# Stage boundaries by column halves: x updated and turned half by half in a transformer kernel

## The chip, the core and the metric

The kernel runs on one core of one Trainium2 chip. The time is device microseconds of one execution. Four compute engines matter: TensorE (PE, with its weight loads shown apart as PEld), VectorE (DVE), ScalarE (ACT) and GpSimd (POOL); SyncE (SP) issues the loads. Each engine takes its instructions strictly in the order in which they are written; semaphores tie the engines together.

## What is computed

Two layers of (gated feed-forward, mixer, gated feed-forward), then one block with a second mixer and 32 routed experts, on 256 tokens of width 1024 in float32:

```python
for l in range(DEPTH):                       # DEPTH = 2
    x = x + 0.5 * swiglu_ffn(rms_norm(x, ffn1_norm[l]), ffn1_w_gate[l], ffn1_w_up[l], ffn1_w_down[l])
    h = rms_norm(x, mix_norm[l])
    proj = h @ w_in[l]                       # retention and latent attention on the parts of proj
    ...
    x = x + jnp.concatenate([y_ret, y_mla], axis=-1) @ w_o[l]
    x = x + 0.5 * swiglu_ffn(rms_norm(x, ffn2_norm[l]), ffn2_w_gate[l], ffn2_w_up[l], ffn2_w_down[l])
...
x = x + merged @ w_out[l]                    # second mixer
x = x + hier_moe(rmsnorm(x, g_ffn[l]), ...)  # experts
```

`swiglu_ffn` is (silu(h Wg) * (h Wu)) Wd with 2816 inner columns, and `rms_norm` divides a row by the root of its mean square.

## The kernel before

**Stages.** The plan is ffn, mid, ffn, ffn, mid, ffn, mix2, and then the experts ("mid" is the mixer of the first block, "mix2" that of the second). PE works through the stages without a break of its own; between two stages lies a boundary, six of them among the seven stages of the plan. Boundaries are numbered here by the stage that begins: 1 and 4 are ffn to mid, 2 and 5 mid to ffn, 3 is ffn to ffn, 6 is ffn to mix2.

**Products.** Every float32 factor is split in a high part (rounded, by ACT: `split_hi`, L830) and a rest (by DVE: `split_lo`, L1285), and a product is three PE products (`three`, L2084 to L2086), or, where the row factor is stacked as high and rest in `hboth`, one of 512 columns and one of 256 (L2125, L2131). Weights pass through a ring of six slots (`whi`, `wlo`); `split_used`, `hi_ready` and `lo_ready` count uses and splits. A stage's first four half-jobs of weights are split ahead, at the end of the stage before; the rests of the last two of them are left for the start of the stage itself (`late_split`, L1293).

**The boundary.** x lies in `x[128, t, 1024]` for two token halves t; the running sums of a stage lie in four PSUM banks Y[2t+h] for t and column half h. At the end of a stage DVE adds the sums to x (`update_x`, L1363, four instructions). PE turns x into depth blocks of 128 columns (`norm_columns` on PE, L2102: 16 transposes, half g by half g, in each for both t). ACT makes the high part of each block times its gain (`norm_columns`, L838, 8 instructions), DVE the rest (L1328, 8 instructions), and PE's first products wait for `hlo_ready`, block by block. Beside this ACT sums the squares of each token half (`norm_square`, L844, two of them), DVE makes the mean (`norm_mean`, L1320), POOL the root (L735), and DVE spreads it (`norm_scale`, L1340 to L1344); in ffn and mix2 stages PE turns it into a row (`row_scale`, L2111, which waits for `rb_ready`). DVE's order there is: rests of the eight blocks, mean, late split 0, scale (waits for POOL), late split 1.

**The end of an ffn stage.** The 22 chunks of 128 inner columns are done one after another. PE runs two chunks ahead: the gate and up products of chunk 21 are followed by `down(20)` (12 products) and `down(21)` (12 products). The activation of a chunk passes through ACT and DVE in turns (window, L868 to L877 and L1378 to L1395); its last step, `act_lo` (L1394), releases the chunk's down products by `actlo_ready`.

**The start of a stage.** `first_gate_up` (ffn) does the high products of gate and up for all eight blocks, then their low products, then `gate_up(1)` with `row_scale` ahead of it. `linear((0, 1), ...)` (mid) and `linear_columns((0, 1), ...)` (mix2) do four half-jobs; job 0 covers depth blocks 0 to 3, job 1 blocks 4 to 7, each half-job two blocks. Their order is (0,0), (1,0), (0,1), (1,1); the third and fourth are the ones that are split late.

Of the kernel before, what the change touches and what calls it, by code (L numbers as in the profile page):

```python
# [9 lines left out]
ALU = mybir.AluOpType  # L10
# [81 lines left out]
def program(nc, a, out, stages):  # L92
    with ExitStack() as ctx:
# [320 lines left out]

        def turned_bank(i, k):

            return bank[(6, 7, 0, 1)[k // 2] if plan[i][0][0] == "ffn" else 4 + k // 2]
# [40 lines left out]
        def mid_pos(i, job, half):  # L458

            m, n = plan[i][2], 3 * batches(i)  # L460
            if job < 2:
                return first4(m)[2 * half + job]
            if (job, half) == (n - 1, 1):
                return m + 2 * n - 3
            return m + 2 * (job - 2) + half

        def mid_order(i, o):

            n = 3 * batches(i)
            tail = {2 * n - 5: (0, 0, True), 2 * n - 4: (1, 0, True), 2 * n - 3: (n - 1, 1, False),  # L470
                    2 * n - 2: (0, 1, True), 2 * n - 1: (1, 1, True)}
            return tail.get(o, (2 + o // 2, o % 2, False))

        def mid_jobs(l):
# [16 lines left out]
            for k in (2, 3, 0, 1):  # L491
                jobs.append((wo[l, k * S:(k + 1) * S, :].rearrange("(k p) (c n) -> p c k n", p=P, n=512), HALF))
            return jobs
# [329 lines left out]
        def _(act):  # L823
# [8 lines left out]
            def norm_columns(i):  # L832
# [3 lines left out]
                for k in range(KC):  # L836
# [4 lines left out]
            def norm_square(i, t):  # L841

                act.wait_ge(x_ready, 4 * i + 2 * t - 2) if i else act.wait_ge(rest_loaded if t else x_loaded, 32)
# [13 lines left out]
            def ffn(i):  # L857
# [8 lines left out]
                def window(c, o, r, last=False):  # L866
# [11 lines left out]
                    for j in range(2):  # L878
                        split_hi(plan[i + 1][0] if last else st, (b + k + 1) % 2, batch_value(b + k + 1, r),
                                 j, o % 2, m + 3 * c + 1 + j, m + 3 * o + 1 + j)  # L880
# [27 lines left out]
            def mixer(i):  # L908
# [55 lines left out]
                for t in range(T):  # L964
                    nc.scalar.activation(b4[:, t, :], bank[1 + 2 * t][:, 0:CB], ACT.Identity, scale=nr[:, 0, t:t + 1])
                for t in range(T):
                    nc.scalar.activation(sq[:, t, :], bank[1 + 2 * t][:, 0:CB], ACT.Square, scale=nr[:, 0, t:t + 1]).then_inc(b4sq_ready, 1)
# [65 lines left out]
                for t in range(T):  # L1033
                    act.wait_ge(yrt_ready, 2 * z + t + 1)
                    nc.scalar.activation(hhi[:, 0:4, t * P:(t + 1) * P], bank[5 + 2 * t][:].rearrange("p (k c) -> p k c", c=P),
# [220 lines left out]
            for i, (st, b, m) in enumerate(plan):  # L1256
                norm_square(i, 0)
                if i == 0:
                    norm_square(i, 1)
                norm_columns(i)  # L1260
                if i == 0:
                    first_splits(0)
                    sines()
                else:
                    norm_square(i, 1)
# [5 lines left out]
        def _(dve):  # L1271
# [21 lines left out]
            def late_split(i, job):  # L1293

                st, b, m = plan[i]
                split_lo(st, b % 2, job, 1, first4(m)[2 + job], first4(m)[2 + job])
# [25 lines left out]
            def norm_columns(i):  # L1322
# [3 lines left out]
                for k in range(KC):  # L1326
# [19 lines left out]
            def result(i, t, h):  # L1346
# [3 lines left out]
                elif plan[i][0][0] == "ffn":  # L1350
                    dve.wait_ge(y_ready, ends_of(i) + 2 * t + h + 1)
                elif (t, h) == (1, 0):
                    job, half = (17, 0) if plan[i][0][0] == "mid" else (28, 1)
# [3 lines left out]

            def update_row(i, scale, t):

                for h in range(2):  # L1360
                    result(i, t, h)
                    by = nr[:, scale, t:t + 1] if isinstance(scale, int) else scale
                    nc.vector.scalar_tensor_tensor(x[:, t, h * 512:(h + 1) * 512], Y[2 * t + h][:], by,  # L1363
                                                   x[:, t, h * 512:(h + 1) * 512],
                                                   ALU.mult, ALU.add).then_inc(x_ready, 1)

            def update_x(i, scale):
                for t in range(T):
                    update_row(i, scale, t)

            def ffn(i):
# [6 lines left out]
                def window(c, o, last=False):  # L1378
# [19 lines left out]
                    for j in range(2):  # L1398
                        split_lo(plan[i + 1][0] if last else st, (b + k + 1) % 2, j, o % 2,
# [10 lines left out]
                update_x(i, 1)  # L1410
# [1437 lines left out]
```

## Time and profile before

| | |
|---|---|
| median of 3 runs | 1619.2 us (1618.02 to 1619.93) |
| profiled execution | 1619.11 us, of which the span of the trace is 1617.2 us |
| PE busy | 1482.7 us (92%), 10839 products |
| DVE, ACT, POOL busy | 62%, 43%, 4% |
| chain that ended last | PE 73%, DMA 19%, DVE 4%, ACT 2% |
| PE waiting for experts' weights (L2746) | 110.3 us, 22 times |

The page's slices show two regimes. For some 70% of the span PE stands at 90% or more busy in every slice, with DMA at a third to two thirds; in the last 30%, the experts, DMA is at 90% or more and PE at 60 to 70%. All six boundaries lie in the first regime, at about 196, 306, 491, 677, 786 and 972 us.

### The profile page before, as it was taken

The numbers are of one execution on the slowest core, as the hardware profiler recorded it, in microseconds if no ns is written. First come the engines' busy times: TensorE is split into PE (matmuls) and PEld (weight loads), VectorE is DVE, ScalarE is ACT, GpSimd is POOL, SyncE is SP. The second block draws the span as 40 slices with busy tenths as digits, with TensorE's granted clock in tenths as the row PEclk, the third lists the DMA queues.
The fourth block names the chain that finished last, engine by engine and source line by source line (L and its number), as shares of the span: only waits on it lengthen the run. The fifth ranks groups of instructions, "written<-read, shape, count | busy, mean of one in ns | idle before, by whom it ended". The sixth has DMA issues, their size and how long they took to land.

```text
span 1617.2 us, 28426 instructions
## 1 busy us (share of the span) xinstructions
PE 1482.7 (92%) x10839; PEld 1159.5 (72%) x10840; DVE 1004.6 (62%) x1858; ACT 702.9 (43%) x1216; POOL 67.6 (4%) x88
## 2 busy tenths in 40 slices
PE   9999999999999999999999999999999776666666
PEld 7888888888888888888888889888854333333333
DVE  6777788677777777788677767988743321222122
ACT  6555566555555555666555556856320000000000
POOL 0000040000001000030200000001000000000000
PEclk9999999999999999999999999999999988888788
DMA  9665365365555655363465654454999999999997
GB/s 325 205 206 182 114 236 193 105 218 187 191 185 171 220 181 192 103 234 130 152 208 183 206 182 157 131 182 145 402 395 414 428 431 432 433 425 434 429 433 311
DMA packets 150205, 407.91 MB, mean 252 GB/s; under 512 B 5360, under 2 KB 98912, under 8 KB 140032
## 3 DMA queue, kind: packets, MB, share of 16 engines
q1 hardware_dynamic: 148800, 404.28, 67.6%
q0 software_dynamic: 1344, 2.80, 0.8%
q8 instruction: 41, 0.67, 0.2%
q14 instruction: 20, 0.16, 0.0%
HBM read 406.00 MB, written 1.05 MB: 252 GB/s over the span
## 4 chain that ended last, share of the span: by engine, by line
PE 73%; DMA 19%; DVE 4%; ACT 2%; issue 1%; SPq 0%; DVEq 0%; ACTq 0%
PE bank L2125 20%; DMA expert_gu<-in_exp_gu 18%; PE bank L2131 10%; PE bank L2084 10%; PE bank L2085 10%; PE bank L2086 10%; PE bank L2746 5%; DVE wlo L1285 1%; PE bank L2766 1%; PE bank L2675 1%; DMA raw<-in_ffn_w_up 1%; PE bank L2701 1%; PE bank L2457 0%; ACT whi L830 0%; DVE small L1430 0%
## 5 line engine op out<-in xcount | busy, mean ns | idle before, releaser
L1285 DVE TENSOR_TENSOR wlo<-raw,whi 128x1024 fp32r<-128x1024 f32 (+1 forms) x396 | 449.0, 1182 | 65.2 <-ACT whi L830 65.0
L830 ACT ACTIVATE whi<-raw 128x1024 fp32r<-128x1024 f32 (+1 forms) x396 | 382.7, 1021 | 69.5 <-PE bank L2086 68.1
L2125 PE MATMUL bank<-hboth,whi 128*128 128x512 f32 x1408 | 350.6, 391 | 1.9 <-DVE hboth L1328 1.4
L2125 PEld LDWEIGHTS bank<-hboth,whi 128*128 128x128 f32 x1408 | 258.3, 188 | 53.5 <-issue 2.0
L2746 PE MATMUL bank<-expert_gu,h_e 128*32 128x256 f32 x1984 | 155.4, 481 | 115.1 <-DMA expert_gu<-in_exp_gu 110.3
L2746 PEld LDWEIGHTS bank<-expert_gu,h_e 128*32 128x32 f32 x1984 | 76.7, 137 | 193.1 <-issue 173.5
L2131 PEld LDWEIGHTS bank<-hboth,wlo 128*128 128x128 f32 x1408 | 191.6, 190 | 13.4
L2131 PE MATMUL bank<-hboth,wlo 128*128 128x256 f32 x1408 | 195.7, 282 | 0.0
L2021 DVE SCALAR_TENSOR_TENSOR e_sg<-e_th,bank 128x128 f32<-128x128 f32 x33 | 9.5, 287 | 288.7 <-ACT e_th L1241 288.7
L2084 PE MATMUL bank<-whi,hboth 128*128 128x512 f32 (+2 forms) x384 | 150.3, 391 | 1.4 <-DVE hboth L1328 0.9
L2086 PE MATMUL bank<-whi,hboth 128*128 128x512 f32 (+2 forms) x384 | 146.8, 382 | 0.0
L2085 PE MATMUL bank<-wlo,hboth 128*128 128x512 f32 (+2 forms) x384 | 146.7, 382 | 0.0
L2084 PE MATMUL bank<-whi,act_hi 128*128 128x512 f32 x352 | 138.0, 392 | 0.0
L2085 PE MATMUL bank<-wlo,act_hi 128*128 128x512 f32 x352 | 138.0, 392 | 0.0
L2086 PE MATMUL bank<-whi,act_lo 128*128 128x512 f32 x352 | 137.0, 389 | 0.0
L1241 ACT ACTIVATE e_th<-bank 128x128 f32<-128x128 f32 x33 | 9.2, 278 | 266.6 <-PE bank L2746 266.2
L872 ACT ACTIVATE th<-gr 128x256 f32<-128x256 f32 x88 | 36.8, 418 | 131.6 <-DVE gr L1383 131.6
L2084 PEld LDWEIGHTS bank<-whi,hboth 128*128 128x128 f32 x384 | 72.2, 188 | 17.0 <-issue 3.1
L2086 PEld LDWEIGHTS bank<-whi,hboth 128*128 128x128 f32 x384 | 72.1, 188 | 13.6
L2085 PEld LDWEIGHTS bank<-wlo,hboth 128*128 128x128 f32 x384 | 72.3, 188 | 12.0
L877 ACT ACTIVATE act_hi<-act_f 128x256 fp32r<-128x256 f32 x88 | 36.8, 418 | 91.7 <-DVE act_f L1391 91.7
L2086 PEld LDWEIGHTS bank<-whi,act_lo 128*128 128x128 f32 x352 | 66.1, 188 | 14.4
(392 smaller groups left out, 1779.5 us busy)
## 6 DMA issues: line engine op xcount, KB each, us to landing
expert_gu<-in_exp_gu SPq DMA_DIRECT2D x24, 4096.0 KB, 38.1
expert_dn<-in_exp_dn SPq DMA_DIRECT2D x29, 2048.0 KB, 38.7
raw<-in_ffn_w_gate SPq DMA_DIRECT2D x44, 1024.0 KB, 5.5
raw<-in_ffn_w_up SPq DMA_DIRECT2D x44, 1024.0 KB, 7.4
raw<-in_ffn_w_down SPq DMA_DIRECT2D x44, 1024.0 KB, 4.9
raw<-in_w_in SPq DMA_DIRECT2D x36, 1024.0 KB, 5.2
expert_gu<-in_exp_gu SPq DMA_DIRECT2D x8, 2048.0 KB, 18.6
expert_gu<-in_exp_gu SPq DMA_DIRECT2D x10, 1024.0 KB, 8.5
```

What stands on the lines that cost most here:

```text
L830: nc.scalar.activation(slot_view(whi, slot, src), src, ACT.Copy).then_inc(hi_ready, inc)
L872: nc.scalar.activation(th[:, o % 2, :], gr[:, o % 2, :], ACT.Tanh, scale=0.5).then_inc(th_ready, 1)
L877: nc.scalar.activation(act_hi[:, o % 2, :], act_f[:, o % 2, :], ACT.Copy).then_inc(acthi_ready, 1)
L1285: nc.vector.tensor_tensor(slot_view(wlo, slot, src), src, slot_view(whi, slot, src).bitcast(F32), ALU.subtract).then_inc(lo_ready, inc)
L2084: nc.tensor.matmul(o, sh, mh, start=first, stop=False, skip_group_check=shared)
L2085: nc.tensor.matmul(o, sh, ml, start=False, stop=False, skip_group_check=shared)
L2086: return nc.tensor.matmul(o, sl, mh, start=False, stop=last, skip_group_check=shared)
L2125: nc.tensor.matmul(out_[:], wh[:, k, :], hboth[:, k, :, :], start=k == 0, stop=False, skip_group_check=True)
L2131: ins = nc.tensor.matmul(out_[:, 0:S], wl[:, k, :], hhi[:, k, :], start=False, stop=k == KC - 1, skip_group_check=True)
L2675: ins = nc.tensor.matmul(Y[2 * t + q_ // 2][:, (q_ % 2) * S:(q_ % 2 + 1) * S], give[rows_, t * P:(t + 1) * P], y_sb[rows_, :], start=False ...
L2701: ins = nc.tensor.matmul(bank[6][BS * q_:BS * (q_ + 1), 0:D // Q], take[:, t, :], xn[:, t, q_ * (D // Q):(q_ + 1) * (D // Q)], start=t == ...
L2746: ins = nc.tensor.matmul(bank[4][BS * q_:BS * (q_ + 1), 0:2 * P], h_e[:, c, :], gu(c, q_), start=c == 0, stop=c == KC - 1, tile_position=( ...
```

## The change

- **End of an ffn stage.** The last two chunks' down products go by column halves: chunk 20 half 0, chunk 21 half 0, chunk 20 half 1, then the first eight transposes of the next stage (`turn(i + 1, 0)`), then chunk 21 half 1. The sums of an ffn stage lie in other banks (`sums_of`), half 0 in banks 0 and 1.
- **End of a mid stage.** The last two jobs of `w_o` are cut by column halves instead of by rows; for each half both token halves are done, and the eight transposes stand ahead of the last quarter (half 1, token half 1).
- **DVE.** The ending stage updates half 0 of x only; the next stage's start makes the rests of blocks 0 to 3, updates half 1 of x, makes the rests of blocks 4 to 7, and goes on as before (mean, late split 0, scale, late split 1).
- **ACT.** High parts of blocks 0 to 3, square of token half 0, high parts of blocks 4 to 7, square of token half 1 (before: square 0, eight high parts, square 1).
- **Start of a stage.** In an ffn, gate and up do high products of blocks 0 to 3, the other eight transposes, low products of blocks 0 to 3, then high and low products of blocks 4 to 7. In mid and mix2 the half-jobs go (0,0), (0,1), (1,0), (1,1), and the other eight transposes stand behind the first.

The core of the diff:

```diff
+        def begin(st):
+            return [(0, 0), (1, 0), (0, 1), (1, 1)] if st[0] == "ffn" else [(0, 0), (0, 1), (1, 0), (1, 1)]
+        def sums_of(i, t, h):
+            return bank[(0, 2, 1, 3)[2 * t + h]] if plan[i][0][0] == "ffn" else Y[2 * t + h]
...
@@ scalar
-                norm_square(i, 0)
-                norm_columns(i)
                 else:
+                    norm_columns(i, range(0, 4))
+                    norm_square(i, 0)
+                    norm_columns(i, range(4, KC))
                     norm_square(i, 1)
...
@@ vector
-                update_x(i, 1)
+                update_half(i, 0)
...
                 else:
+                    norm_columns(i, range(0, 4))
+                    update_half(i - 1, 1)
+                    norm_columns(i, range(4, KC))
                     if i == 1:
                         cosines()
                     norm_mean(i)
                     late_split(i, 0)
+                    norm_scale(i)
                     late_split(i, 1)
...
@@ tensor
+                    for some in (range(0, 4), range(4, KC)) if i else (range(KC),):
+                        for both in [(gate, up)] if i else [(gate,), (up,)]:
+                            for _, _, _, mm, _ in both:
+                                pe.wait_ge(hi_ready, mm + 1)
+                            for k in some:
+                                pe.wait_ge(hlo_ready, turned(i) + k + 1)
+                                for out_, wh, _, _, _ in both:
+                                    high_product(out_, wh, k)
+                        if some[0] == 0 and i:
+                            turn(i, 1)
+                        for out_, _, wl, mm, used in (gate, up):
+                            low_products(out_, wl, mm, used, some)
...
-                down(20, 20, m + 60, m + 60, False, False)
-                down(21, 21, m + 63, m + 63, False, True)
+                for c in (20, 21):
+                    pe.wait_ge(lo_ready, m + 3 * c + 1)
+                    pe.wait_ge(actlo_ready, base + c + 1)
+                    for t in range(T):
+                        down_part(c, t, 0, c == 21, y_ready if c == 21 else None)
+                for t in range(T):
+                    down_part(20, t, 1, False, split_used if t else None)
+                turn(i + 1, 0)
+                for t in range(T):
+                    down_part(21, t, 1, True, y_ready)
...
                     for e, (job, half) in list(enumerate(every))[part]:
+                        if jobs[0] == 0 and e == 1:
+                            turn(i, 1)
...
-                for t in range(T):
-                    for job in (16, 17):
+                for h in range(2):
+                    for t in range(T):
+                        if h and t:
+                            turn(i + 1, 0)
```

**PE, end of the first ffn stage.** The rows are the down products of chunks 20 and 21 (`bank0` to `bank3` hold the sums, `whi`/`wlo` the weights, `act_hi`/`act_lo` the activation); the first product of chunk 20, in bank 0, stands just ahead. Before:

```order
L2085 MATMUL bank0<-wlo_51,act_hi_65 128x512
L2086 MATMUL bank0<-whi_50,act_lo_66 128x512
L2084 MATMUL bank1<-whi_50,act_hi_65 128x512
L2085 MATMUL bank1<-wlo_51,act_hi_65 128x512
L2086 MATMUL bank1<-whi_50,act_lo_66 128x512
L2084 MATMUL bank2<-whi_50,act_hi_65 128x512
L2085 MATMUL bank2<-wlo_51,act_hi_65 128x512
L2086 MATMUL bank2<-whi_50,act_lo_66 128x512
L2084 MATMUL bank3<-whi_50,act_hi_65 128x512
L2085 MATMUL bank3<-wlo_51,act_hi_65 128x512
L2086 MATMUL bank3<-whi_50,act_lo_66 128x512
L2084 MATMUL bank0<-whi_50,act_hi_65 128x512 [waits actlo_ready,lo_ready]
```

The last of these rows is chunk 21's first. The same place after:

```order
L2114 MATMUL bank0<-wlo_51,act_hi_65 128x512
L2115 MATMUL bank0<-whi_50,act_lo_66 128x512
L2113 MATMUL bank1<-whi_50,act_hi_65 128x512
L2114 MATMUL bank1<-wlo_51,act_hi_65 128x512
L2115 MATMUL bank1<-whi_50,act_lo_66 128x512
L2113 MATMUL bank0<-whi_50,act_hi_65 128x512 [waits actlo_ready,lo_ready]
L2114 MATMUL bank0<-wlo_51,act_hi_65 128x512
L2115 MATMUL bank0<-whi_50,act_lo_66 128x512
L2113 MATMUL bank1<-whi_50,act_hi_65 128x512
L2114 MATMUL bank1<-wlo_51,act_hi_65 128x512
L2115 MATMUL bank1<-whi_50,act_lo_66 128x512
L2113 MATMUL bank2<-whi_50,act_hi_65 128x512
```

Chunk 21's first product, which waits for `actlo_ready`, stands behind six products of chunk 20 instead of twelve.

**PE, start of the second ffn stage (boundary 2).** Gate and up products on the depth blocks (`bank4`, `bank5`), from block 3 on; `x` turned goes to banks 0 and 1. Before:

```order
L2125 MATMUL bank4<-hboth_54,whi_50 128x512 [waits hlo_ready]
L2125 MATMUL bank5<-hboth_54,whi_50 128x512
L2125 MATMUL bank4<-hboth_54,whi_50 128x512 [waits hlo_ready]
L2125 MATMUL bank5<-hboth_54,whi_50 128x512
L2125 MATMUL bank4<-hboth_54,whi_50 128x512 [waits hlo_ready]
L2125 MATMUL bank5<-hboth_54,whi_50 128x512
L2125 MATMUL bank4<-hboth_54,whi_50 128x512 [waits hlo_ready]
L2125 MATMUL bank5<-hboth_54,whi_50 128x512
L2125 MATMUL bank4<-hboth_54,whi_50 128x512 [waits hlo_ready]
L2125 MATMUL bank5<-hboth_54,whi_50 128x512
L2131 MATMUL bank4<-hboth_54,wlo_51 128x256 [waits lo_ready]
L2131 MATMUL bank4<-hboth_54,wlo_51 128x256 x7
```

After, again from block 3 on:

```order
L2153 MATMUL bank4<-hboth_54,whi_50 128x512 [waits hlo_ready]
L2153 MATMUL bank5<-hboth_54,whi_50 128x512
L2130 MATMUL bank0<-ident_159,x_52 128x128 [waits x_ready]
L2130 MATMUL bank0<-ident_159,x_52 128x128
L2130 MATMUL bank1<-ident_159,x_52 128x128 x2
L2130 MATMUL bank0<-ident_159,x_52 128x128 [waits x_ready]
L2130 MATMUL bank0<-ident_159,x_52 128x128
L2130 MATMUL bank1<-ident_159,x_52 128x128 x2
L2159 MATMUL bank4<-hboth_54,wlo_51 128x256 [waits lo_ready]
L2159 MATMUL bank4<-hboth_54,wlo_51 128x256 x3
L2159 MATMUL bank5<-hboth_54,wlo_51 128x256 [waits lo_ready]
L2159 MATMUL bank5<-hboth_54,wlo_51 128x256 x3
```

The second eight transposes and half of the low products stand between blocks 3 and 4; `row_scale` follows the last low product in both.

**DVE, start of the first mid stage (boundary 1).** x updates (`x`), rests of the blocks (`hboth`), cosines (`turns`, `cos_r`, `cos_m`, in this stage alone), the mean (`small`) and, in the last row, late split 0 (`wlo`). Before:

```order
L1363 SCALAR_TENSOR_TENSOR x_52<-bank1,nr_60,x_52 128x512 [waits y_ready]
L1363 SCALAR_TENSOR_TENSOR x_52<-bank2,nr_60,x_52 128x512 [waits y_ready]
L1363 SCALAR_TENSOR_TENSOR x_52<-bank3,nr_60,x_52 128x512 [waits y_ready]
L1328 SCALAR_TENSOR_TENSOR hboth_54<-bank4,gcols_59,hboth_54 128x256 [waits hhi_ready] x2
L1328 SCALAR_TENSOR_TENSOR hboth_54<-bank5,gcols_59,hboth_54 128x256 [waits hhi_ready] x2
L1328 SCALAR_TENSOR_TENSOR hboth_54<-bank6,gcols_59,hboth_54 128x256 [waits hhi_ready] x2
L1328 SCALAR_TENSOR_TENSOR hboth_54<-bank7,gcols_59,hboth_54 128x256 [waits hhi_ready] x2
L2055 TENSOR_TENSOR turns_220<-turns_220 128x160 [waits sines_ready]
L2056 TENSOR_SCALAR cos_r_162<-turns_220 128x128 [waits dve_step]
L2057 TENSOR_SCALAR cos_m_164<-turns_220 128x32
L1320 TENSOR_SCALAR small_170<-small_170 128x2 [waits squares_ready,dve_step]
L1285 TENSOR_TENSOR wlo_51<-raw_49,whi_50 128x832 [waits hi_ready]
```

After:

```order
L1380 SCALAR_TENSOR_TENSOR x_52<-bank1,nr_60,x_52 128x512 [waits y_ready]
L1346 SCALAR_TENSOR_TENSOR hboth_54<-bank4,gcols_59,hboth_54 128x256 [waits hhi_ready] x2
L1346 SCALAR_TENSOR_TENSOR hboth_54<-bank5,gcols_59,hboth_54 128x256 [waits hhi_ready] x2
L1380 SCALAR_TENSOR_TENSOR x_52<-bank2,nr_60,x_52 128x512 [waits y_ready]
L1380 SCALAR_TENSOR_TENSOR x_52<-bank3,nr_60,x_52 128x512 [waits y_ready]
L1346 SCALAR_TENSOR_TENSOR hboth_54<-bank6,gcols_59,hboth_54 128x256 [waits hhi_ready] x2
L1346 SCALAR_TENSOR_TENSOR hboth_54<-bank7,gcols_59,hboth_54 128x256 [waits hhi_ready] x2
L2083 TENSOR_TENSOR turns_220<-turns_220 128x160 [waits sines_ready]
L2084 TENSOR_SCALAR cos_r_162<-turns_220 128x128 [waits dve_step]
L2085 TENSOR_SCALAR cos_m_164<-turns_220 128x32
L1338 TENSOR_SCALAR small_170<-small_170 128x2 [waits squares_ready,dve_step]
L1303 TENSOR_TENSOR wlo_51<-raw_49,whi_50 128x832 [waits hi_ready]
```

Two x updates moved between the rests of blocks 3 and 4; the mean and late split 0 still stand behind all eight rests.

## Rows read from the trace of the kernel before

**Rows 1.** Waits: engine and line waiting, releaser: us in total, times, longest.

```profile
PE bank L2084 <- DVE hboth L1328: 1.4, 3, 0.5
PE bank L2125 <- DVE hboth L1328: 1.4, 3, 0.5
```

**Rows 2.** Timeline, end of the first ffn: start us, us, engine, line, operation [idle before].

```profile
190.81 0.40 PE L2084 MATMUL bank<-whi,act_hi 128*128 128x512 f32 x1
...
192.87 0.42 DVE L1394 TENSOR_TENSOR act_lo<-act_f,act_hi 128x256 fp32r<-128x256 f32 x1 [0.49 <-ACT act_hi L877]
...
193.56 0.39 PE L2084 MATMUL bank<-whi,act_hi 128*128 128x512 f32 x1
...
194.45 2.80 DVE L1363 SCALAR_TENSOR_TENSOR x<-bank,nr,x 128x512 f32<-128x512 f32 x4 [1.16 <-PE bank L2086]
```

**Rows 3.** Timeline, boundary 1, start of the first mid stage.

```profile
196.29 1.91 PE L2102 MATMUL bank<-ident,x 128*128 128x128 f32 x16
...
197.15 3.03 ACT L838 ACTIVATE hboth<-bank,gcols 128x256 fp32r<-128x256 f32 x8
198.02 3.23 DVE L1328 SCALAR_TENSOR_TENSOR hboth<-bank,gcols,hboth 128x256 fp32r<-128x256 f32 x8 [0.78 <-ACT hboth L838]
...
198.66 0.43 PE L2084 MATMUL bank<-whi,hboth 128*128 128x416 f32 x1 [0.45 <-DVE hboth L1328]
...
200.02 1.11 ACT L844 ACTIVATE xn<-x 128x1024 f32<-128x1024 f32 x1
...
201.17 0.31 DVE L2055 TENSOR_TENSOR turns<-turns 128x160 f32<-128x160 f32 x1
...
201.87 0.17 DVE L1320 TENSOR_SCALAR small<-small 128x2 f32<-128x2 f32 x1
...
201.95 1.02 DVE L1285 TENSOR_TENSOR wlo<-raw,whi 128x832 fp32r<-128x832 f32 x1
...
207.75 0.40 PE L2084 MATMUL bank<-whi,hboth 128*128 128x512 f32 x1
```

**Rows 4.** Timeline, boundary 2, mid to ffn.

```profile
305.63 1.91 PE L2102 MATMUL bank<-ident,x 128*128 128x128 f32 x16
...
307.99 3.87 PE L2125 MATMUL bank<-hboth,whi 128*128 128x512 f32 x16 [0.45 <-DVE hboth L1328]
309.35 1.11 ACT L844 ACTIVATE xn<-x 128x1024 f32<-128x1024 f32 x1
...
310.59 0.17 DVE L1320 TENSOR_SCALAR small<-small 128x2 f32<-128x2 f32 x1
...
311.70 2.08 PE L2131 MATMUL bank<-hboth,wlo 128*128 128x256 f32 x16
...
312.62 0.36 DVE L1344 COPY rb<-nr 128x128 f32<-128x128 f32 x2
...
313.61 0.61 PE L2111 MATMUL bank<-ident,rb 128*128 128x128 f32 x4
```

**Rows 5.** Timeline, boundary 3, ffn to ffn.

```profile
491.29 1.91 PE L2102 MATMUL bank<-ident,x 128*128 128x128 f32 x16
...
499.30 0.61 PE L2111 MATMUL bank<-ident,rb 128*128 128x128 f32 x4
```

**Rows 6.** Timeline, boundary 6, start of mix2.

```profile
974.32 0.36 PE L2084 MATMUL bank<-hboth,whi 128*128 128x256 f32 x1 [0.45 <-DVE hboth L1328]
...
976.99 1.22 DVE L1285 TENSOR_TENSOR wlo<-raw,whi 128x1024 fp32r<-128x1024 f32 x1
...
983.03 0.61 PE L2111 MATMUL bank<-ident,rb 128*128 128x128 f32 x4
```

**Rows 7.** Windows: us; busy PE, PEld, DVE, ACT, POOL (count); PEclk, DMA share, GB/s.

```profile
186.00:199.00 13.00, 12.55 (x72) 10.76 (x71) 8.77 (x16) 7.24 (x16) 0.00 (x0) 1.00 0.09 30
...
1278.00:1282.00 4.00, 1.59 (x16) 0.82 (x20) 0.00 (x0) 0.00 (x0) 0.00 (x0) 0.52 0.94 401
```

**Rows 8.** Timeline of PE, in the experts.

```profile
1280.41 5.91 PE L2746 MATMUL bank<-expert_gu,h_e 128*32 128x256 f32 x64 [5.89 <-DMA expert_gu<-in_exp_gu]
```

More of the change, by code:

```diff
@@ L461, in mid_pos @@
             if job < 2:
-                return first4(m)[2 * half + job]
+                return first4(m)[begin(plan[i][0]).index((job, half))]
             if (job, half) == (n - 1, 1):
@@ L1398, in window @@
                     for j in range(2):
-                        split_lo(plan[i + 1][0] if last else st, (b + k + 1) % 2, j, o % 2,
+                        job, half = begin(plan[i + 1][0])[2 * (o % 2) + j] if last else (j, o % 2)
+                        split_lo(plan[i + 1][0] if last else st, (b + k + 1) % 2, job, half,
                                  m + 3 * c + 1 + j, m + 3 * o + 1 + j)
@@ L2070, in _ @@
                     late_split(i, 0)
[L2071 to L2074 removed]
+                    norm_scale(i)
                     late_split(i, 1)
@@ L2172, in down, with down_part @@
                         ins.then_inc(split_used, used)
+                def down_part(c, t, h, last, signal):
+                    wh, wl = (w[:, (m + 3 * c) % SLOTS, h * 512:(h + 1) * 512] for w in (whi, wlo))
+                    ins = three(sums_of(i, t, h)[:], act_hi[:, c % 2, t * P:(t + 1) * P], act_lo[:, c % 2, t * P:(t + 1) * P], wh, wl, False, last)
+                    if signal is not None:
+                        ins.then_inc(signal, 1)
                 f4 = first4(m)
@@ L2196, in use @@
                     last = (job, half) == (3 * batches(i) - 1, 1)
-                    ins.then_inc(y_ready if last else split_used, 2 if (job, half) == (1, 0) else 1)
+                    ins.then_inc(y_ready if last else split_used, 2 if (job, half) == begin(st)[1] else 1)
                 def split_parts(job, half, n):
@@ L2400, in use @@
                     last = (job, half) == (3 * batches(i) - 1, 1)
-                    ins.then_inc(y_ready if last else split_used, 2 if (job, half) == (1, 0) else 1)
+                    ins.then_inc(y_ready if last else split_used, 2 if (job, half) == begin(st)[1] else 1)
                 def halves_of(jobs):
-                    return [(0, 0), (1, 0), (0, 1), (1, 1)] if jobs[0] == 0 else [(j, h) for j in jobs for h in range(2)]
+                    return begin(st) if jobs[0] == 0 else [(j, h) for j in jobs for h in range(2)]
                 def split_parts(job, half, n):
@@ L2427, in linear_columns @@
                     for e, (job, half) in enumerate(halves_of(jobs)):
+                        if jobs[0] == 0 and e == 1:
+                            turn(i, 1)
                         wh, wl = split_parts(job, half, 512)
```

134 lines of the change are left out of this document (67 added, 67 removed).

## The prediction

> **What bounds the kernel now.** I read the page's busy shares first: up to the experts PE is busy in nearly every slice, so an edit there is worth what it does to PE's own sequence. Next the waits of PE. Only two of its groups belong to boundaries: six waits, one at each, for the first rests of x, 1.4 + 1.4 = 2.8 us in all, 0.5 at the longest [rows 1]. That is all the idle time that the change can fill: done perfectly it gives 2.8 us, 0.17% of the time. Around 0.2% is about what a measurement of this kernel can tell from no change, so I count 3.2 us as the bound. Then the timelines of the boundaries, for what PE finds ready only just in time, since such a margin becomes a wait once PE asks earlier.
>
> **Units.** A down product takes (193.56 − 190.81)/12 = 0.229 us [rows 2], six of them 1.37. Sixteen transposes take 1.91 [rows 3], so eight take 0.96. Sixteen high products of an ffn take 311.70 − 307.99 = 3.71 and sixteen low ones 313.61 − 311.70 = 1.91 [rows 4]: eight are 1.86 and 0.96. A half-job in a mid is (207.75 − 198.66)/4 = 2.27 [rows 3], in mix2 (983.03 − 974.32)/3 = 2.90 [rows 6]. From the first transpose of a group on, ACT begins the high parts 0.86 later, DVE the rests 1.73 later, PE products 2.37 later [rows 3]. DVE makes four rests in 1.62, half of 3.23 [rows 3]; two x updates take 1.40, half of 2.80 [rows 2]. Four high parts take half of 200.02 − 197.15, 1.44 [rows 3]; from the start of the square to the mean it is 1.24, from the mean to the spread roots (312.98) 2.39 [rows 4]. PE starts 0.27 after DVE's last instruction ahead of it: `act_lo` ends at 193.29, chunk 21 starts at 193.56 [rows 2].
>
> **Step 1: chunk 21 is asked for earlier (four ffn ends).** Before, the twelve products of chunk 20 just cover the activation of chunk 21: the next row of PE starts 0.27 after `act_lo` [rows 2], with next to no slack. Now six products stand ahead. PE asks at 190.81 + 1.37 = 192.18 and gets the factor for 193.56: a new wait of 1.38 us. All that PE has behind it (18 products, 8 transposes) is queued behind that wait. From 193.56 on: six products of chunk 21, six of chunk 20, so the first transpose stands at 196.3, where it stood before [rows 3]; 0.96 for eight transposes and 1.37 for the last six products end at 198.6; the first rest is there at 196.29 + 2.37 = 198.66. So the next stage begins exactly when it did. The hole of 0.45 and eight transposes have been filled, and the same 1.38 lost ahead of them. The other eight transposes are still to be done.
>
> **Step 2: ffn to mid (boundaries 1 and 4).** After one half-job, at 200.93, PE turns half 1. DVE has finished four rests at 198.02 + 1.62 = 199.64 and both updates by about 201.1, in time for the second group of four transposes. PE stands behind them and the half-job (0,1) at 200.93 + 0.96 + 2.27 = 204.16, and asks for (1,0), a late split. On DVE that split stands behind the mean, the mean behind the square of token half 1, and that square now behind high parts which need the second turn: high parts from 200.93 + 0.86 = 201.79, square 203.23, mean 204.47, split 0.08 later [rows 3], 1.02 long, product 0.27 later: 205.84. That is a wait of 1.68. Before, the same split ended at 202.97 [rows 3] and PE asked at 198.66 + 2 x 2.27 = 203.20: slack almost nil. In boundary 1 DVE also has cosines between rests and mean, 201.87 − 201.17 = 0.70 [rows 3]: rests end at 200.93 + 1.73 + 1.62 = 204.28, mean 204.98, product 206.35, a wait of 2.19. The second late split follows the roots and is ready about when the next half-job ends; I add nothing. Cost: 0.96 + 2.19 = 3.15 and 0.96 + 1.68 = 2.64.
>
> **Step 3: ffn to mix2 (boundary 6).** The same with half-jobs of 2.90 and a split of 1.22 [rows 6]. Counted from the second turn, PE asks at 0.96 + 2.90 = 3.86; the split gives 0.86 + 1.44 + 1.24 + 0.08 + 1.22 + 0.27 = 5.11. Cost 0.96 + 1.25 = 2.2.
>
> **Step 4: mid to ffn (boundaries 2 and 5).** There is no wait ahead here: twelve products fewer stand before the first turn, 305.63 − 2.74 = 302.89, and 0.96 + 2.74 later, at 306.59, the ffn begins, against 307.99 [rows 4]. Eight high products end at 308.45; the second turn and eight low products cover 1.91 of the 2.37 until block 4 is ready at 310.82, so the hole of 0.45 is back; 1.86 + 0.96 end at 313.64, where the row of `row_scale` stood before (313.61) [rows 4]. Nothing is gained. But the roots are late: high parts 309.31, square 310.75, mean 311.99, roots spread 314.38, PE 314.65. Before, they ended at 312.98, 0.6 ahead of PE [rows 4]. Cost 1.0, twice.
>
> **Step 5: ffn to ffn (boundary 3).** With step 1 the first turn stands at 491.29 as before [rows 5] and products begin at 493.66; eight end at 495.52. DVE's rests end at 494.64 and its updates at about 496.05, so the last four transposes wait until 496.2 and end at 496.7. The high parts of blocks 4 and 5 follow at 496.6 and end with block 7 at 498.05, then the mean at 499.3 and the roots at 501.7: PE at 501.95 against 499.30 [rows 5]. PE's own products would be there at 500.9. Cost 2.7.
>
> **Sum.** 3.15 + 2.64 + 2.2 + 2 x 1.0 + 2.7 = 12.7 us. All later work of a stage hangs on PE, which has no idle time there to give back, and the experts' loads are released by the end of mix2, so I take it through to the end. The profiled execution took 1619.11; the median of the runs, 1619.2, is the same within 0.1. Forecast 1619.2 + 12.7 = 1631.9. What moves at no cost: the splits of jobs 16 and 17, whose last ones are asked for later than before (half 1 is the second half of 48 products now), and the slots that they free, which the next stage's first splits take while PE has 2.27 us or more of products in hand. If that cover failed, PE would wait for one split, 1.2 us [rows 6]. The bounds: what PE must do even if no late split or root were late is 3 x 0.96 and, in boundary 3, 500.9 − 499.3 = 1.6, 4.5 in all; above, a semaphore step of 0.27 more in each of ten waits, 2.7, gives 15.4.
>
> **Rivals.** *Only the turn counts (1623.7).* If mean, roots and late splits end in time, 4.5 us remain. For it: some offsets are read in an undisturbed order, and ACT may run ahead where it waits less. Against it: slacks of 0.2 and 0.6 [rows 3, 4] and chains longer by over a microsecond.
>
> *The design works (1616.4), not slower.* The mechanism is the cover ahead of the turn: if chunk 21's `act_lo` came within the six products, 1.37 us after the first of chunk 20, and the splits in time, the holes of 2.8 us would be filled and the time be 1616.4, within the bound of no change. It decides at 1.37: `act_lo` ends 193.29 − 190.81 = 2.48 after that first product [rows 2], and no step of its chain is shortened. So this is unlikely.
>
> *The clock falls (about 1644).* Through 186 to 199 the granted clock is 1.00, 2.4 GHz, with a hole of 0.45 and 1.91 of transposes in it [rows 7]. It fell to 0.52 in 1278 to 1282, the level of 1.2 GHz, after PE had stood idle for 5.89 us [rows 7, 8]. The new holes, 1.38 and then 0.96 of transposes with up to 2.2 of waiting close by, lie between. If each of six boundaries were at half speed for the four microseconds of that row, they would lose 2 us each, 12 more: 1644. The Trainium skill (TensorE: Matmul & The Clock Gate, section Part 4: PE-mode transpose) says that transposes do not count as busy in the way that products do, which speaks for this rival; at the boundary in rows 7 the trace does not show it, since the clock held.
>
> **How the numbers follow.** Forecast 1631.9: 0.77, its own range 1627.5 to 1635.5. Only the turn: 0.11. Clock: 0.06. Design works: 0.06. The range runs from 1624.0 to 1636.0, taking in the space between the turn alone and the whole sum. Faster by over 0.2% needs more than all idle time there is: 0.02. Same: 0.06, from the design and part of its neighbourhood. Slower: 0.92.
>
> **What would show it.** In the trace after: PE waits for `act_lo` of about 1.4 us, four times; for `wlo` of 1.3 to 2.2, three times; before `row_scale` about 1.0, three times; the first product of a stage after an ffn no earlier than before; a hole of 0.45 for rests only in ffn starts. The forecast is wrong if PE waits there for none of these, if the clock in those stretches is not 1.00, or if later stages give time back.

## The result and the profile after

The changed kernel takes 1630.5 us (1630.16 to 1632.32, 4 runs), the kernel before 1619.1 beside it (1618.02 to 1619.93): a ratio of 1.0078, interval 1.0066 to 1.0090, 11.5 us slower. In a later set of runs the ratio was 1.0074 (1.0060 to 1.0087). The profiled execution took 1630.47 us, of which the span is 1628.4; before it was 1617.2.

The list of PE's waits answers rows 1. Where the kernel before had six waits at the boundaries, 2.8 us, there are now these (engine, line, releaser: us in total, times, longest):

```profile
PE bank L2113 <- DVE act_lo L1421: 4.3, 4, 1.1
PE bank L2113 <- DVE wlo L1303: 4.1, 3, 1.8
...
PE bank L2139 <- DVE rb L1362: 1.8, 3, 0.6
...
PE bank L2153 <- DVE hboth L1346: 1.1, 3, 0.4
```

Four waits for chunk 21's `act_lo`, one at each ffn end; three for a late split, in the mixer stages; three for the spread roots ahead of `row_scale`, in the ffn stages; and three for the rests of block 4, ahead of the second half of an ffn start, where the kernel before had six for the rests of block 0. Together 11.3 us, where 2.8 stood.

Boundary 1 in the timeline of the changed kernel, to be laid beside rows 2 and 3 (start, length, engine, line, operation, idle before and what ended it):

```profile
190.90 0.40 PE L2113 MATMUL bank<-whi,act_hi 128*128 128x512 f32 x1
...
192.95 0.43 DVE L1421 TENSOR_TENSOR act_lo<-act_f,act_hi 128x256 fp32r<-128x256 f32 x1 [0.48 <-ACT act_hi L892]
...
193.53 0.47 PE L2113 MATMUL bank<-whi,act_hi 128*128 128x512 f32 x1 [1.08 <-DVE act_lo L1421]
...
196.37 1.03 PE L2130 MATMUL bank<-ident,x 128*128 128x128 f32 x8
...
198.73 0.43 PE L2113 MATMUL bank<-whi,hboth 128*128 128x416 f32 x1
...
201.08 1.04 PE L2130 MATMUL bank<-ident,x 128*128 128x128 f32 x8
...
203.37 1.07 ACT L859 ACTIVATE xn<-x 128x1024 f32<-128x1024 f32 x1
...
205.16 1.02 DVE L1303 TENSOR_TENSOR wlo<-raw,whi 128x832 fp32r<-128x832 f32 x1
...
206.23 0.46 PE L2113 MATMUL bank<-whi,hboth 128*128 128x416 f32 x1 [1.85 <-DVE wlo L1303]
...
210.85 0.39 PE L2113 MATMUL bank<-whi,hboth 128*128 128x512 f32 x1
```

Chunk 21 begins at 193.53 (193.56 before), the first transposes at 196.37 (196.29), the stage's first product at 198.73 (198.66). All that the early turn and the early first blocks save has been lost ahead of them, waiting for `act_lo`. From there on the stage only loses: the second turn at 201.08, then 1.85 us for a split that stands behind the mean; the next linear begins at 210.85 and not at 207.75.

Boundary 2, for rows 4:

```profile
306.01 1.04 PE L2130 MATMUL bank<-ident,x 128*128 128x128 f32 x8
...
311.44 1.03 PE L2130 MATMUL bank<-ident,x 128*128 128x128 f32 x8
...
313.80 2.07 PE L2153 MATMUL bank<-hboth,whi 128*128 128x512 f32 x8 [0.37 <-DVE hboth L1346]
...
314.93 0.17 DVE L1338 TENSOR_SCALAR small<-small 128x2 f32<-128x2 f32 x1
315.01 1.22 DVE L1303 TENSOR_TENSOR wlo<-raw,whi 128x1024 fp32r<-128x1024 f32 x1
315.18 1.60 POOL L750 TENSOR_TENSOR nr<-small,minus_half 128x2 f32<-128x2 f32 x1 [38.32 <-DVE small L1338]
...
316.96 0.35 DVE L1362 COPY rb<-nr 128x128 f32<-128x128 f32 x2
...
317.37 0.71 PE L2139 MATMUL bank<-ident,rb 128*128 128x128 f32 x4 [0.56 <-DVE rb L1362]
```

One chain is to be followed: second turn, rests, mean at 314.93, root on POOL until 316.78, spread roots, `row_scale`. PE asks 0.56 before the chain ends.

The same two marks can be read at each boundary, the first transposes and a fixed product behind the stage's start (the next linear in a mid, `row_scale` elsewhere). The shift at the second mark less the shift at the first is what the boundary costs. At boundaries 2 and 5 twelve products fewer stand ahead of the first turn, so their 2.74 us (the prediction's unit) are added to its shift.

| boundary | first transposes, before, after | second mark, before, after | cost | forecast |
|---|---|---|---|---|
| 1 | 196.29, 196.37 | 207.75, 210.85 | 3.10 − 0.08 = 3.02 | 3.15 |
| 2 | 305.63, 306.01 | 313.61, 317.37 | 3.76 − 3.12 = 0.64 | 1.0 |
| 3 | 491.29, 495.10 | 499.30, 505.49 | 6.19 − 3.81 = 2.38 | 2.7 |
| 4 | 676.94, 683.20 | 688.40, 697.17 | 8.77 − 6.26 = 2.51 | 2.64 |
| 5 | 786.29, 792.32 | 794.28, 803.75 | 9.47 − 8.77 = 0.70 | 1.0 |
| 6 | 971.96, 981.50 | 983.03, 994.62 | 11.59 − 9.54 = 2.05 | 2.2 |

The sum is 11.3 us; the experts' transposes stand at 1185.50 where they stood at 1173.91, and the span is 11.2 longer.

### The profile page after: what moved, and what is told of

Read it like the earlier page. It is cut to its first block, busy times and chain, and to the rows that moved or that the text cites. A ratio compares the mean times of both kernels' runs of the same rounds, so it can differ in the third digit from the quotient of the medians.

```text
span 1628.4 us, 28429 instructions
## 1 busy us (share of the span) xinstructions
PE 1485.5 (91%) x10839; PEld 1159.6 (71%) x10840; DVE 1004.9 (62%) x1858; ACT 702.6 (43%) x1216; POOL 67.6 (4%) x88
## 4 chain that ended last, share of the span: by engine, by line
PE 72%; DMA 19%; DVE 5%; ACT 3%; issue 1%; POOL 0%; SPq 0%; DVEq 0%; ACTq 0%
PE bank L2153 19%; DMA expert_gu<-in_exp_gu 18%; PE bank L2113 10%; PE bank L2159 10%; PE bank L2114 10%; PE bank L2115 10%; PE bank L2799 5%; DVE wlo L1303 2%; PE bank L2819 1%; PE bank L2728 1%; DMA raw<-in_ffn_w_up 1%; PE bank L2754 1%; ACT hboth L853 1%; PE bank L2130 1%; PE bank L2510 0%
## 5 line engine op out<-in xcount | busy, mean ns | idle before, releaser
L2113 PEld LDWEIGHTS bank<-whi,act_hi 128*128 128x128 f32 x352 | 66.5, 189 | 17.1 <-issue 5.9
```

Source lines behind the costliest of these rows:

```text
L2113: nc.tensor.matmul(o, sh, mh, start=first, stop=False, skip_group_check=shared)
```

## The experiments

The theory: three chains that PE now asks for too early (`act_lo`; the late split behind the mean; the roots behind the second turn), each a wait on the path, and the second turn's own transposes. Rivals: only the turn counts and the waits hide each other; the clock falls.

**e1, more cover ahead of chunk 21.** In the four ffn ends both halves of chunk 20 stand ahead of it.

```
                 for c in (20, 21):
...
                     for t in range(T):
                         down_part(c, t, 0, ...)
-                for t in range(T):
-                    down_part(20, t, 1, False, split_used if t else None)
+                    if c == 20:
+                        for t in range(T):
+                            down_part(20, t, 1, False, split_used if t else None)
                 turn(i + 1, 0)
```

> The changed kernel with one edit: at the four ffn ends all twelve products of chunk 20 (both column halves) stand ahead of chunk 21's first half, instead of the six of one half; then chunk 21's first half, the first turn, chunk 21's second half. My theory: the wait of chunk 21 on act_lo (1.08 us by the trace of the changed kernel, 4 times, 4.3 in all) is on the path and vanishes, since 1.37 us more of products lie ahead of it; but the turn now stands right behind the half that it turns, and waits for x: 0.27 ahead of the transposes of the first row block and some 0.29 ahead of those of the second, 0.55 each, 2.2 in all. Time 1630.5 - 4.3 + 2.2 = 1628.4 us. If the act_lo wait were covered by another one behind it, the time would be 1630.5 or, with the new wait, 1632.7. If the turn did not have to wait: 1626.2.

Measured: 1627.7 us beside 1618.1 of the kernel before, ratio 1.0059 (1.0045 to 1.0072). The four waits for `act_lo` are gone from the list, and in the timeline the turn waits instead:

```profile
194.93 1.33 PE L2130 MATMUL bank<-ident,x 128*128 128x128 f32 x8 [0.17 <-DVE x L1380]
```

It starts 0.17 late and takes 1.33 where it took 1.03 (196.37 above), 0.47 in all against the 0.55 expected. From the second turn of boundary 2 to the first of boundary 3 it takes 182.64 us (494.50 − 311.86), the changed kernel 183.66 (495.10 − 311.44); between the two turns 4.58 against 4.28: a net gain of 0.72 at this end. So the wait for `act_lo` is on the path, and it can't be removed for nothing by this order: what covers `act_lo` uncovers x.

**e2, the second turn twice.** The eight transposes of the second turn are made once more, without a signal, ahead of the real ones.

```
+                            turn(i, 1, False)
                             turn(i, 1)
```

> The changed kernel with the second turn of all six boundaries made twice: eight transposes that write the same values once more, ahead of the eight that give the signal. It prices the eight transposes by themselves. My theory: the second turn stands whole on the path, and eight transposes cost 0.79 us there: 6 x 0.79 = 4.7, time 1635.2 us; with the 0.96 that the prediction took, 5.8 and 1636.3 us. If the waits behind the turn (late low parts, root) took it up, the time would stay near 1630.5 us and those waits would shrink; by my theory they keep their length (4.1 and 1.8 us), because they hang on the same turn.

Measured: 1636.1 us, ratio 1.0108 (1.0093 to 1.0124), 0.0030 above the changed kernel or 4.9 us. In the trace the stretch from the second turn of boundary 2 to the next first turn grows from 183.66 to 184.52, from the one of boundary 3 on from 183.82 to 184.72: 0.86 and 0.90 for eight transposes, between the two figures. The waits behind the turn keep their length (4.1 and 1.8 us), so nothing takes it up.

**e3, the late splits ahead of the rests.** DVE's two late splits move to where it idles for the second turn.

```
                     update_half(i - 1, 1)
+                    late_split(i, 0)
+                    late_split(i, 1)
                     norm_columns(i, range(4, KC))
...
                     norm_mean(i)
-                    late_split(i, 0)
                     norm_scale(i)
-                    late_split(i, 1)
```

> The changed kernel with one edit on DVE: the two late low parts of the first weights stand right behind the update of x's second half, ahead of the rests 4 to 7, where DVE idles 1.7 us (boundary 1) and 2.6 us (boundary 2) in the trace of the changed kernel, and not behind the mean and the root. My theory: the waits of PE on the late low parts (4.1 us over the boundaries 1, 4 and 6) vanish and nothing takes their place, since the two parts take 2.04 us and delay the rests by 0.3 us at most: 1626.4 us. Rival: PE then waits at the same products for the rests of blocks 4 to 7 or for something else of the second turn, and the time stays at 1630.5 us. The waits on the broadcast root (1.8 us) stay in either case.

Measured: 1622.8 us, ratio 1.0030 (1.0018 to 1.0041): 7.8 us less than the 1.0078 of the changed kernel, where 4.1 was expected. By the traces it is 6.9 up to the experts' transposes (1178.61 against 1185.50). The waits for late splits are gone, as the theory said, but so are those for the roots, which were expected to stay. DVE and POOL at boundary 2 show why:

```profile
308.19 2.35 DVE L1303 TENSOR_TENSOR wlo<-raw,whi 128x1024 fp32r<-128x1024 f32 x2
310.85 1.66 DVE L1346 SCALAR_TENSOR_TENSOR hboth<-bank,gcols,hboth 128x256 fp32r<-128x256 f32 x4 [0.31 <-ACT hboth L853]
312.61 0.17 DVE L1338 TENSOR_SCALAR small<-small 128x2 f32<-128x2 f32 x1
...
312.86 0.70 POOL L750 TENSOR_TENSOR nr<-small,minus_half 128x2 f32<-128x2 f32 x1 [38.31 <-DVE small L1338]
```

The root takes POOL 0.70 us here and 1.60 in the changed kernel, where DVE makes a split at that time. One split thus stood behind the mean and made the root behind it longer. At boundary 3 the price is seen: there DVE has no idle time, the two splits delay the rests, and the hole ahead of block 4 grows to 1.14 us; the list's total for `hboth` is 1.9 instead of 1.1.

**e4, `row_scale` later.** PE makes the products of `row_scale` behind four high products of chunk 1's gate.

```
-                        if scale and e == 0:
-                            row_scale(i)
                         pe.wait_ge(lo_ready, mm + 1)
                         for k in range(KC):
+                            if scale and e == 0 and k == 4:
+                                row_scale(i)
                             high_product(out_, wh, k)
```

> The changed kernel with one edit on PE: in the ffn stages the two products that spread the root over the columns stand behind the first four high products of chunk 1's gate (0.9 us of work) and not ahead of them. My theory: PE's waits for the broadcast root (0.6 us at boundaries 2, 3 and 5, 1.8 in all) are on the path and vanish: 1628.7 us. Rival: the scaling column reaches ACT and DVE later by 0.3 us, the first activation is late by as much, and chunk 0's down product waits in place of it: between 1629.6 and 1630.5 us.

Measured: 1628.9 us, ratio 1.0066 (1.0052 to 1.0080): 1.9 us less than the changed kernel by the ratios, near the figure of my theory, but with intervals that can't tell 0.9 from 1.8 us. The waits can:

```profile
PE bank L2113 <- DVE act_lo L1421: 5.4, 7, 1.1
```

The waits for the roots have gone, and three new ones for `act_lo` of 0.33 to 0.36 stand at chunk 0's down product. From the second turn of boundary 2 to the next first turn it is 183.43 us against 183.66, at boundary 3 to 4 183.54 against 183.82, at 5 to 6 183.40 against 183.76: 0.9 us in all. So by the trace half of the 1.8 is gained, and the other half comes back as the rival said: the roots are also the start of the first activation, and a wait taken from PE's sequence comes back in part at that.

**e5 and e8, the change carried on.** e5 joins e3 with an ffn end in which three of chunk 20's four groups stand ahead of chunk 21's first half and the fourth behind it. e8 splits that last group, two of its three passes ahead and one behind (`pass_of(t, n)` issues pass n), and in the ffn stages puts the second late split back behind the roots. The edit on PE in e8:

```
                     for t in range(T):
                         down_part(c, t, 0, ...)
+                    if c == 20:
+                        down_part(20, 0, 1, False, None)
+                        pass_of(1, 0)
+                        pass_of(1, 1)
+                    else:
+                        pass_of(1, 2).then_inc(split_used, 1)
                 turn(i + 1, 0)
```

> The changed kernel with two edits together: the two late low parts ahead of the rests 4 to 7 (as in e3, which took 1622.8 us beside 1618.1 of the kernel before), and at the ffn ends three products of chunk 20 in place of two ahead of chunk 21's first half, the fourth between that half and the turn. My theory, that the waits are independent of each other and each on the path: the act_lo wait goes from 1.08 to 0.39 us (0.69 us is one product group), 2.8 us over four ends, and the turn does not wait for x, since 0.69 us of products lies between; 1620.0 us, 1.9 above the kernel before. Rival: the turn waits for x by the 0.45 us that e1 showed, 1621.8 us. What would be left by my theory is 4 x 0.39 of act_lo, the holes on the rests (1.9) and six second turns of 0.79, less the six holes of 0.45 of the kernel before.

> e5 carried as far as its design goes, with two edits: at the ffn ends two of the three products of chunk 20's last group also stand ahead of chunk 21's first half and the third between that half and the turn, and in the ffn stages the second late low part goes back behind the root's scaling. My theory: the act_lo wait of 0.39 us vanishes four times, against some 0.1 us of waiting for x at the turn each time (1.2 us gained), and the hole of 1.15 us ahead of block 4 at boundary 3 falls to 0.37 as in the changed kernel (0.8 us): 1620.7 - 2.0 = 1618.7 us, no faster than the kernel before (1618.3). What keeps it there: six second turns of 0.79 us, 4.7 in all, against the holes of 0.45 us that the kernel before has six times, 2.7, and what is left of the holes. Rival, that the design pays once its waits are gone: 1616 us or less.

Measured: e5 1620.7 us beside 1618.3, ratio 1.0011 (1.0002 to 1.0021); the wait for `act_lo` is 0.40 four times, the turn does not wait for x. e8 1619.0 beside 1618.7, ratio 1.0004 (0.9995 to 1.0013). Of boundary waits e8's list has one line left:

```profile
PE bank L2156 <- DVE hboth L1346: 1.1, 3, 0.4
```

Both came out within 1 us of what was expected. So the three chains explain the loss: with their waits gone from the list the design of the change is level with the kernel before, and no faster.

Why it is no faster was put down in the expectations to six second turns of 0.79 us. That can't be it: both kernels make sixteen transposes at each boundary and 10839 products in all, so the second turn is no added work. The trace of e8 shows other pauses, which the list of waits all but leaves out. At its first ffn end:

```profile
193.05 0.39 PE L2234 MATMUL bank<-wlo,act_hi 128*128 128x512 f32 x1
193.38 0.47 PE L2116 MATMUL bank<-whi,act_hi 128*128 128x512 f32 x1
...
194.83 0.39 PE L2234 MATMUL bank<-whi,act_lo 128*128 128x512 f32 x1
195.16 1.33 PE L2133 MATMUL bank<-ident,x 128*128 128x128 f32 x8
196.25 0.47 PE L2116 MATMUL bank<-whi,act_hi 128*128 128x512 f32 x1
```

Chunk 21's first product (193.38) and the first turn (195.16) start 0.33 us behind the product ahead of them and not 0.23, and the turn takes 1.09 up to the next product where in e5 it takes 0.79, since its second four transposes wait for x. From start to start the sixteen transposes with their hole take 0.48 us less than before (1.88 against 2.36), the 24 down products of chunks 20 and 21 take 0.50 more (5.98 against 5.48); the other three ffn ends read alike. With the three holes left ahead of block 4 this uses up all that the closed holes give.

**e6, e7 and e9, the six holes of the kernel before.** Those wait because DVE makes the rest of block 0 only when ACT has finished the pair 0, 1, which share a PSUM bank. e6 takes the blocks in the order 0, 2, 1, 3, 4, 6, 5, 7 on ACT and DVE, one bank apart, ACT waiting for DVE; e7 is e5 with that order; e9 changes only the first blocks, from the second stage on, so that ACT hardly waits.

```
+        FIRST = (0, 2, 4, 1, 3, 5, 6, 7)
+        THEN = (0, 2, 1, 3, 4, 5, 6, 7)
...
-                for k in range(KC):
+                for k in FIRST if i else range(KC):
                     act.wait_ge(tr_ready, turned(i) + k // 2 * 2 + 2)
+                    if i and k in (1, 3):
+                        act.wait_ge(hlo_ready, rest_at(i, k - 1))
```

> The kernel before, with its stage boundaries as they are, and one edit: ACT and DVE take the eight depth blocks in the order 0, 2, 1, 3, 4, 6, 5, 7, in which neighbours lie in different PSUM banks, so that DVE makes the rest of a block as soon as ACT has its high part, while ACT reads the other bank (ACT waits for DVE's reading of a bank before it reads its second block); TensorE's products follow that order in the ffn stages. My theory: the first product no longer waits for the high parts of a pair, one part of 0.38 us is off its chain at six boundaries, and the hole of 0.45 us ahead of the first product falls to 0.07: 1618.1 - 2.3 = 1615.8 us. Rival: the lockstep of ACT and DVE makes the later blocks late, holes open ahead of them, and the time stays within 1 us of 1618.1 us.

> e5 with the order by banks of e6 in both halves of the stage start. My theory: the holes on the rests of blocks 4 to 7 (0.38, 1.14 and 0.38 us in e3) shrink by 0.38 each: 1.1 us below e5, 1618.9 us, and so no faster than the kernel before, because the second turn's 0.79 us six times and the rest of the act_lo wait stay. Rival, that the split of the turn pays once its waits are gone: under 1616 us.

> The kernel before with the idea of e6 in a form without its two costs: the first stage is left as it was, and only the first rests are brought forward. ACT takes the blocks in the order 0, 2, 4, 1, 3, 5, 6, 7, DVE in the order 0, 2, 1, 3, 4, 5, 6, 7, so that no part of ACT waits for DVE. My theory: the first product comes 0.38 us sooner at six boundaries; in the mixer stages (1, 4, 6) that is kept, 0.38 each; in the ffn stages (2, 3, 5) the third product waits for block 1 and 0.15 is left: 1.6 us, 1616.7 beside 1618.3 us of the kernel before. Rival: the chain of squares, mean and root sets the pace in the ffn stages, as the waits of 0.3 us on the broadcast root in e6 hint, and the time stays within 0.8 us of the kernel before.

Measured: e6 1620.9 us, ratio 1.0015 (1.0006 to 1.0024); e7 1623.5, ratio 1.0027 (1.0018 to 1.0036); both missed. e6's six holes did go, but its first stage lost more: there the order delays ACT's first splits, PE waits 2.51 us for them instead of 0.39, and the first boundary stands at 197.85 instead of 196.29. In the ffn stages ACT in step with DVE takes 3.83 us for eight high parts instead of 3.03, and the roots come late (0.8 us of new waits for them). e7's first stage loses as much (2.53 us of waiting for the splits against 0.42 in e5), and its hole of 1.15 at boundary 3 stays. e9, without both, has 1617.4 us beside 1618.7: ratio 0.9992 (0.9983 to 1.0001), 1.3 us less where 1.6 was expected. Its boundary 1:

```profile
195.78 1.91 PE L2111 MATMUL bank<-ident,x 128*128 128x128 f32 x16
...
196.64 3.17 ACT L847 ACTIVATE hboth<-bank,gcols 128x256 fp32r<-128x256 f32 x8
197.15 0.87 DVE L1337 SCALAR_TENSOR_TENSOR hboth<-bank,gcols,hboth 128x256 fp32r<-128x256 f32 x2 [0.41 <-ACT hboth L847]
...
197.78 0.43 PE L2093 MATMUL bank<-whi,hboth 128*128 128x416 f32 x1
```

The first product stands 2.00 us behind the first transpose, 2.37 before [rows 3], and the hole is all but closed (0.08 us). Yet boundary 1 gains nothing: from its first transpose to the next linear it is 11.45 us (195.78 to 207.23), before 11.46, because PE now waits for the late split. In e9's trace boundaries 4 and 6 gain 0.30 and 0.38, the ffn starts less than 0.1 each, 0.9 in all; another 0.5 stands ahead of boundary 1, in the first stage, which the edit leaves as it was. So part of the 1.3 may not be the edit's. e9 has the lowest median of all the kernels here, and its interval still touches 1: by these runs it can't be called faster.

**The changed kernel once more, for the clock.**

> The changed kernel unchanged, on the chip of these runs. 1630.7 us is expected from its ratio of 1.0078. In its first profile the granted clock stayed at 1.00 behind the wait of 1.85 us at boundary 1; in the profiles of e1, e2 and e4, which have the same wait, it fell to 0.50 there for 3.5 us, and the stage took 1.55 us longer, while e3, which has no wait there, stayed at 1.00. If the fall comes by chance behind that wait, this profile can show it, and the times spread over some 1.5 us; if it needs an edit of e1, e2 or e4, it shows none.

Measured: 1630.3 us (1629.91 to 1632.32). In its profile the stretch from boundary 1's second turn to boundary 2's first turn is 106.49 us (306.98 − 200.49), in the first profile 104.93. The windows behind the wait of 1.85 show the difference (window, its length, then busy us and counts of PE, PEld, DVE, ACT and POOL, granted clock, DMA share, GB/s); first this run, in which the product behind the wait starts at 205.6:

```profile
205.00:206.00 1.00, 0.36 (x2) 0.36 (x3) 0.58 (x1) 1.00 (x2) 1.00 (x1) 1.00 0.00 0
206.00:207.00 1.00, 1.00 (x5) 0.97 (x4) 0.80 (x3) 1.00 (x2) 1.00 (x5) 0.59 0.00 0
207.00:208.00 1.00, 1.00 (x4) 0.96 (x4) 1.00 (x2) 0.73 (x1) 0.81 (x1) 0.50 0.00 0
208.00:209.00 1.00, 1.00 (x5) 0.96 (x4) 1.00 (x2) 0.00 (x0) 0.00 (x0) 0.50 0.33 39
209.00:210.00 1.00, 1.00 (x6) 0.97 (x5) 1.00 (x2) 0.18 (x1) 0.00 (x0) 0.71 0.58 217
```

and the first profile of the same kernel, with the product at 206.23:

```profile
206.00:207.00 1.00, 0.77 (x4) 0.77 (x5) 0.39 (x3) 1.00 (x2) 1.00 (x3) 1.00 0.00 0
207.00:208.00 1.00, 1.00 (x7) 1.00 (x6) 1.00 (x3) 1.00 (x2) 1.00 (x3) 1.00 0.00 0
```

Four or five products in a microsecond there, seven here: the granted clock fell to 0.50, the level of 1.2 GHz, after the 1.85 us of standing still, and cost some 1.55 us. e1, e2 and e4 show the same fall at the same place (106.48, 107.34 with eight transposes more, and 106.47 us); e3, e5 and e8, without that wait, stay under 103 us there. The same kernel held its clock in one execution and not in another, so the edit alone does not decide it; the two later waits of 1.33 and 0.94 did not bring it in any of these profiles.

## Why the prediction was right

**Step 1 held.** 1.38 us was the forecast for the wait for `act_lo` and no gain up to the first product: chunk 21 starts within 0.03 of where it did, the transposes 0.08 later. The list of waits gives 1.08 and not 1.38, mainly because it counts idle time from the end of the last product. That product runs 0.39 us in a sequence where the next may start 0.23 after it, and the restart costs some 0.1 more. By e1, whose stretch is 1.02 shorter with 0.17 of new waiting in it, the wait was worth 1.19.

**Steps 2 and 3 held in kind and nearly in size**: 3.02, 2.51 and 2.05 against 3.15, 2.64 and 2.2, with the waits on the late splits of 1.85, 1.33 and 0.94.

**Steps 4 and 5 held in kind, with forecasts 0.3 us too high**: 0.64 and 0.70 against 1.0, and 2.38 against 2.7. Two terms of the units were mis-sized, both small. Eight transposes were put at 0.96, half of the row of sixteen; but a row of products ends with the full length of its last one, and from the start of the second turn to the start of the next product it is 0.79 us (201.08 to 201.87), 0.86 to 0.90 where e2 adds eight more (that next product is followed some 0.08 later than the others). And PE's start behind DVE's last instruction was put at 0.27 throughout, from `act_lo`; behind the spread roots it is 0.06 (316.96 + 0.35 to 317.37).

**The sum** of 12.7 is 11.3 by boundaries and 11.5 by the medians. What was said to move at no cost did: no wait on a high part of the first weights was added at the boundaries.

**Only the turn counts** fell: e3 and e5 gained by taking waits away with the turn in place. **The design works** fell at the point named, `act_lo` within 1.37 us. **The clock falls** was wrong in size and place, but not empty: it fell at one boundary, in some executions, behind the longest of the new waits; the six boundaries at 12 us did not come. In the profile that made the table it did not fall at all.

What the prediction did not see is that part of the chain of the roots was not fixed. The 2.39 us from the mean to the spread roots, taken from rows 4, contain a root that had been lengthened by a split beside it, before the change as after. In the kernel before, at boundary 2:

```profile
310.84 1.60 POOL L735 TENSOR_TENSOR nr<-small,minus_half 128x2 f32<-128x2 f32 x1 [37.09 <-DVE small L1320]
```

The rival in which the design works was put at 1616.4, for the case that the waits go. With them gone from the list e8 is level with the kernel before: the short pauses at the ffn ends had no term in the prediction.

## What to carry to other kernels

Splitting a stage's end and start into halves can pay only the idle time that is there, here 2.8 us, while the busy engine asks three chains for their results earlier, and pauses a little at each result that it gets only just in time. Ask of each such step what the engine will reach next and by how much it was ready before: margins of 0.2 and 0.6 us became six waits. Where a chain is late, look at what shares an engine's queue with it: moving two splits by a few lines gave back 7.8 of the 11.5 us.

## What the hardware showed

**A root on POOL waits for a split on DVE.** POOL's root of two columns takes 0.70 to 0.72 us alone (e3), 1.42 us beside a split of 1.02 and 1.60 to 1.63 beside one of 1.22, and ends 0.55 to 0.58 after the split does (changed kernel, six boundaries). Beside DVE's rests, which read one input from PSUM, it stays at 0.71 (first stage). The Trainium skill (SBUF — State Buffer, section Who interferes with whom) says that a VectorE instruction with two inputs in SBUF contends with a GpSimd instruction that reads SBUF. The split reads `raw` and `whi`, both in SBUF, and the trace agrees: 0.20 us more of split, 0.18 more of root.

**A wait costs more than its entry.** The stretch of the first mid became 2.16 us shorter in e3 (104.93 to 102.77) where a wait of 1.85 was removed, the one that follows 0.78 (183.66 to 182.88) for 0.56: 0.2 to 0.3 us each beyond the entry, for the overlap and the restart told of in step 1.

**The clock can fall behind a wait of 1.85 us** in an otherwise busy stretch, for some 3.4 us, in four of five profiles that have it. Why it held in the fifth stays open.
